# Low-rank and index keys from raw frames in unsplit products, index dots one key head later, 80 own frames instead of 76

**Trace summary.** How to read it: one execution, slowest core, us unless ns; L and a number is a source line. 1 busy time by engine, 2 the same in 40 slices (tenths; PEclk the granted TensorE clock), 3 DMA queues, 4 the chain that set the end, 5 groups by cost and what they waited for, 6 DMA issues and landing times.

```text
span 336.1 us, 4881 instructions; the slowest of 8 cores (329.1 to 336.1 us)
## 1 busy us (share of the span) xinstructions
PE 318.1 (95%) x1893; PEld 246.4 (73%) x1893; DVE 220.7 (66%) x400; ACT 170.2 (51%) x293; POOL 16.1 (5%) x47
## 2 busy tenths in 40 slices
PE   8769999999999999999999989899999999999990
PEld 8658767789536676548886645599999999976660
DVE  1693489999917788567309998544454343679962
ACT  3681541463604974568149865335323224659931
POOL 1011300000100000000001000000000000120000
PEclk9996999999999999999999999999999999999996
DMA  6998573038997004999457979789999999999801
GB/s 125 293 332 236 189 253 126 0 128 258 313 302 252 0 2 159 310 315 318 165 191 259 289 255 329 260 266 309 307 336 331 349 349 348 352 288 314 300 0 37
DMA packets 13191, 80.21 MB, mean 239 GB/s; under 512 B 1708, under 2 KB 1876, under 8 KB 4464
## 3 DMA queue, kind: packets, MB, share of 16 engines
q1 hardware_dynamic: 11696, 74.88, 68.5%
q0 software_dynamic: 1328, 5.01, 4.7%
q10 hardware_dynamic: 144, 0.01, 0.0%
HBM read 78.31 MB, written 1.58 MB: 238 GB/s over the span
## 4 chain that ended last, share of the span: by engine, by line
PE 77%; DVE 7%; DMA 7%; ACT 3%; SPq 2%; issue 1%; DVEq 0%; ACTq 0%
PE ps L1054 29%; DMA slot<-weights 7%; PE ps L1105 5%; PE ps L1100 5%; PE ps L1101 5%; DVE slot_lo L678 5%; PE ps L1139 4%; PE ps L1079 4%; PE ps L1342 3%; PE ps L1067 3%; PE ps L1069 3%; PE ps L1348 3%; ACT row_hi L432 2%; SPq L327 1%; PE ps L1126 1%
## 5 line engine op out<-in xcount | busy, mean ns | idle before, releaser
L678 DVE TENSOR_TENSOR slot_lo<-slot,row_hi 128x1024 fp32r<-128x1024 f32 x73 | 85.9, 1220 | 12.6 <-ACT row_hi L432 12.5
L432 ACT ACTIVATE row_hi<-slot 128x1024 fp32r<-128x1024 f32 x72 | 72.6, 1051 | 23.7 <-DMA slot<-weights 21.6
L1054 PE MATMUL ps<-x1t,slot 128*128 128x76 f32 x704 | 79.0, 275 | 0.0
L1054 PEld LDWEIGHTS ps<-x1t,slot 128*128 128x128 f32 x704 | 78.8, 192 | 0.0
L647 ACT ACTIVATE hc<-hbuf,small_sb 128x76 f32<-128x76 f32 x44 | 16.2, 438 | 31.5 <-DVE hbuf L986 31.5
L1054 PE MATMUL ps<-xn,slot 128*128 128x76 f32 x160 | 20.1, 290 | 2.8 <-DMA slot<-weights 2.8
L1054 PEld LDWEIGHTS ps<-xn,slot 128*128 128x128 f32 x160 | 19.8, 206 | 3.3 <-DMA slot<-weights 3.2
L678 DVE TENSOR_TENSOR hbuf<-ps,root_row 128x304 f32<-128x304 f32 x11 | 5.2, 474 | 21.6 <-PE ps L1054 21.6
L1067 PE MATMUL ps<-xg_hi,row_hi 128*128 128x512 f32 x48 | 19.1, 399 | 0.0
L1069 PE MATMUL ps<-xg_lo,row_hi 128*128 128x512 f32 x48 | 19.0, 395 | 0.0
L996 DVE SCALAR_TENSOR_TENSOR hc<-hbuf,small_sb,hc 128x76 f32<-128x76 f32 x44 | 10.1, 293 | 12.1 <-ACT hc L647 12.1
(11 more groups left out here) (273 smaller groups left out, 541.2 us busy)
## 6 DMA issues: line engine op xcount, KB each, us to landing
slot<-weights SPq DMA_DIRECT2D x67, 1024.0 KB, 8.2
xg<-x_keys_t SPq DMA_DIRECT2D x4, 512.0 KB, 12.0
x_rows_sb<-x_rows POOLq DMA_DIRECT2D x1, 1536.0 KB, 9.2
slot<-weights SPq DMA_DIRECT2D x2, 512.0 KB, 10.1
small_sb<-small SPq DMA_DIRECT2D x1, 624.5 KB, 20.8
gains_sb<-gains POOLq DMA_DIRECT2D x2, 304.0 KB, 9.2
xo<-x_own_t SPq DMA_DIRECT2D x2, 256.0 KB, 4.3
s_in<-state POOLq DMA_DIRECT2D x1, 512.0 KB, 4.9
```

The source lines that it names most:

```text
L432: nc.scalar.activation(row_hi[:, r % HI_SLOTS, :], panels[slot][:, c], ACT.Copy).then_inc(sem("hi_made"), 1)
L678: return nc.vector.tensor_tensor(out, a, b, op)
L1054: ins = pe.matmul(ps[:, BANK[name], w * c:w * c + w], unit(un), x(i), start=(i == 0), stop=(i == k - 1))
```

**Timings so far.**

| what | value |
|---|---|
| median of 3 runs | 338.83 us |
| the profiled execution: its time | 338.24 us |
| its span on the slowest core (core 2) | 336.1 us, granted clock 0.982 of full |
| spans of cores 0 to 7 | 331.5, 330.2, 336.1, 335.1, 335.4, 329.1, 333.8, 335.4 us |
| granted clock of cores 0 to 7 | 0.990, 0.996, 0.982, 0.981, 0.982, 0.993, 0.991, 0.982 |
| core 2, 24 to 32 us: granted clock | 0.60 |
| core 5, 24 to 32 us: granted clock | 1.00 |
| core 2: first product of key head 0 | at 31.75 us |
| core 5: first product of key head 0 | at 26.25 us |
| busy on core 2: TensorE, VectorE, ScalarE | 318.1, 220.7, 170.2 us |

**Reference program.**

```python
def rmsnorm(x, g):
    return x * lax.rsqrt(jnp.mean(x * x, axis=-1, keepdims=True) + EPS) * g

xn = rmsnorm(x, attn_pre_norm)                       # 512 prompt frames (or 64 new ones), width 1024
g_q, g_k, g_v, g_low, g_r, a_q, a_k, a_v, i_q, i_k, i_w, gates = split(xn @ w_in)
log_a = log_sigmoid(g_low @ w_gla_gate_up + b) / 16  # g_low: 16 columns
A = gated_linear_recurrence(g_q, g_k, g_v, log_a)    # 4 heads
I = sum_h(i_w[h] * relu(i_q[h] @ i_k.T))             # index dots, i_k: 64 columns, 4 heads
B = attend(a_q, a_k, a_v, keys=top_k(I))             # 8 query heads, 2 key heads
x = x + rmsnorm((sig(g_a) * (A @ Wa) + sig(g_b) * (B @ Wb)) @ w_out)
x = x + rmsnorm(conv_ffn(rmsnorm(x)))                # up 1024 -> 5632, width-3 conv, gelu gate, down
```

**Change tried.** Index keys and low-rank inputs (`il`): the gain of the norm is multiplied into the weights (`il_gained`, one VectorE operation), and eight f32 products take the raw frames as they arrive, in place of 24 products of split weights and split frames. The remainder of the frames overwrites the raw ones only after those products have read them. `iq` follows behind `il`, and its second panel is loaded in two halves. ScalarE rounds the core's own frames first. The sum of squares is taken behind key head 0, the index dots behind key head 1, and the head weights are turned within head 1. The warm-up products between the frames are gone. QN is rounded up to a multiple of 16: 80 instead of 76, so that each core computes 78 frames of its own and two of halo; QO falls from 52 to 48.

```diff
--- before.py
+++ after.py
@@ -43,7 +43,7 @@
 IW_AT = LOW_AT[0] + 24
 IL_WIDTH = LOW_AT[1] + RANK
 N = P
-QN = -(-SEQ // (CORES - 1)) + HALO
+QN = -(-(-(-SEQ // (CORES - 1)) + HALO) // 16) * 16
 QO = N - QN
 OWN = QN - HALO
 FIRST = [(SEQ - OWN) * c // (CORES - 2) for c in range(CORES - 1)] + [0]
@@ -52,7 +52,7 @@
 MID = N // 2
 KT = SEQ // P
 ENDS = (HALO + DEC, QN)
-WARM_UP, WARM_AGAIN, WARM_FRAMES = 20, 6, 4
+WARM_UP, WARM_AGAIN = 20, 6
 KEEP_WARM = {"x1t0": 2}
 LATE_ROWS = 4
 GROUPS = KF // 2
@@ -85,12 +85,12 @@
 
 
 ROW = 8
-SECTIONS = [(name, dict(UNIT_COUNTS)[name] // ROW) for name in ("il", "gk", "ak", "av", "ga", "gb", "gv", "wb", "wa", "out", "down")]
+SECTIONS = [(name, dict(UNIT_COUNTS)[name] // ROW) for name in ("gk", "ak", "av", "ga", "gb", "gv", "wb", "wa", "out", "down")]
 ROW0 = {name: sum(c for _, c in SECTIONS[:i]) for i, (name, _) in enumerate(SECTIONS)}
 ROW_UNIT = [UNIT0[name] + ROW * i for name, c in SECTIONS for i in range(c)]
 
-ROW_ENDS = {ROW0["gk"] + h: f"gk{h}" for h in range(GH)} | {ROW0[name]: name for name in ("il", "ak", "av")}
-ROW_ENDS |= {ROW0[name] + c - 1: name + "1" for name, c in SECTIONS if name not in ("il", "gk", "ak", "av")}
+ROW_ENDS = {ROW0["gk"] + h: f"gk{h}" for h in range(GH)} | {ROW0[name]: name for name in ("ak", "av")}
+ROW_ENDS |= {ROW0[name] + c - 1: name + "1" for name, c in SECTIONS if name not in ("gk", "ak", "av")}
 HI_SLOTS = 6
 
 EARLY = {GROUPS - HI_SLOTS // 2 + i: (2 * i, 2 * i + 2) for i in range(HI_SLOTS // 2)}
@@ -189,6 +189,7 @@
         xo_rows, y = at("xo_rows", [QN, D], r_a + 12 * D), at("y_sb", [QN, D], r_a + 12 * D)
         sq = at("sq", [P, KD, SEQ], r_sq)
         relus = at("relus", [P, IH, SEQ], r_relus)
+        il_gained = at("il_gained", [P, ROW * P], r_relus)
         lg = at("lg", [P, QH, SEQ], r_l)
         gla_hi, gla_lo = at("gla_hi", [P, KD, QN], r_l, F32R), at("gla_lo", [P, KD, QN], r_l + 4 * D, F32R)
         mg_hi, mg_lo = at("mg_hi", [P, KD, QN], r_l + 8 * D, F32R), at("mg_lo", [P, KD, QN], r_l + 12 * D, F32R)
@@ -326,7 +327,9 @@
             for q in range(4):
                 sp.dma_start(xg[:, 2 * q:2 * q + 2, N:], xt_d[:, 2 * q:2 * q + 2, :]).then_inc(sem(f"xt{q}_loaded"), 16)
             sp.dma_start(panels[0][:, iq_half], stream_d[0][:, iq_half]).then_inc(slot_loaded[0], 16)
-            for j in range(1, PANELS):
+            sp.dma_start(panels[1][:, il_half], stream_d[1][:, il_half]).then_inc(sem("iq_loaded"), 16)
+            sp.dma_start(panels[1][:, iq_half], stream_d[1][:, iq_half]).then_inc(slot_loaded[1], 16)
+            for j in range(2, PANELS):
                 if j == 3:
                     sp.dma_start(small[:, SMALL_FIRST:], small_d[:, SMALL_FIRST:]).then_inc(sem("small_loaded"), 16)
                 if PREVIOUS[j] is not None:
@@ -442,25 +445,24 @@
             act.wait_ge(sem("gpre_loaded"), 16)
             inverse_root(rso[:, :], "ssq_own", N, sem("rso_ready"))
 
-            act.wait_ge(sem("il_loaded"), 16)
-            nc.scalar.activation(row_hi[:, 0, :], panels[0][:, 0:ROW * P], ACT.Copy).then_inc(sem("hi_made"), 1)
+            act.wait_ge(sem("xo_gained"), 1)
+            nc.scalar.activation(xg_hi[:, :, 0:N], xg[:, :, 0:N], ACT.Copy).then_inc(sem("own_hi_made"), 1)
             for q in range(4):
                 act.wait_ge(sem(f"xt{q}_loaded"), 16)
                 for k in (2 * q, 2 * q + 1):
                     nc.scalar.activation(xg_hi[:, k, N:], xg[:, k, N:], ACT.Copy, scale=sm("gpre")[:, k:k + 1]).then_inc(sem("xg_hi_made"), 1)
                 nc.scalar.activation(sq[:, 2 * q:2 * q + 2, :], xg[:, 2 * q:2 * q + 2, N:], ACT.Square, scale=D ** -0.5).then_inc(sem("sq_ready"), 1)
-            act.wait_ge(sem("xo_gained"), 1)
-            nc.scalar.activation(xg_hi[:, :, 0:N], xg[:, :, 0:N], ACT.Copy).then_inc(sem("own_hi_made"), 1)
             hi("gk", 0, 2)
             filled(act, "iq")
             nc.scalar.activation(iq[:, :, :], blocks("iq", IH // 2, QN), ACT.Copy).then_inc(emptied("iq"), 1)
             inverse_root(rs[:, :], "ssq", SEQ, sem("rs_ready"))
-            act.wait_ge(sem("small_loaded"), 16)
-            hi("gk", 2, GH)
+            hi("gk", 2, 3)
+            act.wait_ge(sem("kidx_ready"), 1)
+            nc.scalar.activation(il_high[ID:2 * ID, :], il[0:ID, :], ACT.Copy).then_inc(sem("il_high_ready"), 1)
             act.wait_ge(sem("xn_ready"), 2)
             nc.scalar.activation(xn_hi[:, :, :], xn[:, :, :], ACT.Copy).then_inc(sem("xn_hi_made"), 1)
-            act.wait_ge(sem("kidx_ready"), 1)
-            nc.scalar.activation(il_high[ID:2 * ID, :], il[0:ID, :], ACT.Copy).then_inc(sem("il_high_ready"), 1)
+            act.wait_ge(sem("small_loaded"), 16)
+            hi("gk", 3, GH)
             filled(act, "iw")
             nc.scalar.activation(iw[:, :], ps[0:QN, BANK["iw"], IW_AT - LOW_AT[0]:IW_AT - LOW_AT[0] + IH], ACT.Copy, scale=IDX_SCALE)\
                 .then_inc(emptied("iw"), 1)
@@ -703,23 +705,29 @@
                 c = slice(KD // 2 * q, KD // 2 * q + KD // 2)
                 tt(xn[:, c, :], xg[:, c, 0:N], rso[:, :].unsqueeze(1).to_broadcast([P, KD // 2, N]), ALU.mult).then_inc(sem("xn_ready"), 1)
 
+            dve.wait_ge(sem("il_loaded"), 16)
+            tt(il_gained[:, :].rearrange("p (k c) -> p k c", k=KD), panels[0][:, 0:ROW * P].rearrange("p (k c) -> p k c", k=KD),
+               sm("gpre").unsqueeze(2).to_broadcast([P, KD, P]), ALU.mult).then_inc(sem("il_gained"), 1)
             filled(dve, "low_own")
             nc.vector.tensor_copy(low_own[ID:IL_WIDTH, :], ps[ID:IL_WIDTH, BANK["low_own"], 0:N]).then_inc(emptied("low_own"), 1)
-            lo("il", 0, 1)
+            dve.wait_ge(sem("own_hi_made"), 1)
+            tt(xg_lo[:, :, 0:N], xg[:, :, 0:N], xg_hi[:, :, 0:N].bitcast(F32), ALU.subtract).then_inc(sem("own_lo_made"), 1)
             for q in range(4):
                 dve.wait_ge(sem("sq_ready"), q + 1)
+                if q < 3:
+                    dve.wait_ge(sem("frames_read"), q + 1)
+                else:
+                    filled(dve, "il")
                 frames_lo(2 * q)
                 frames_lo(2 * q + 1)
                 if q == 3:
-                    dve.wait_ge(sem("own_hi_made"), 1)
-                    tt(xg_lo[:, :, 0:N], xg[:, :, 0:N], xg_hi[:, :, 0:N].bitcast(F32), ALU.subtract).then_inc(sem("own_lo_made"), 1)
+                    lo("gk", 0, 1)
                 ins = tt(sq[:, 2 * q, :], sq[:, 2 * q, :], sq[:, 2 * q + 1, :], ALU.add)
             link(ins)
             tt(sq[:, 0, :], sq[:, 0, :], sq[:, 2, :], ALU.add)
             link(tt(sq[:, 4, :], sq[:, 4, :], sq[:, 6, :], ALU.add))
             tt(sq[:, 0, :], sq[:, 0, :], sq[:, 4, :], ALU.add).then_inc(sem("sq_summed"), 1)
-
-            lo("gk", 0, 1)
+            lo("gk", 1, 2)
             dve.wait_ge(sem("rs_ready"), 1)
             filled(dve, "il")
             tt(il[0:IL_WIDTH, :], ps[0:IL_WIDTH, BANK["il"], :], rs[0:IL_WIDTH, :], ALU.mult).then_inc(emptied("il"), 1)
@@ -737,7 +745,7 @@
                     link(nc.vector.max(m8, score[:, :]))
                     link(nc.vector.match_replace(score[:, :], m8, score[:, :], TAKEN))
 
-            lo("gk", 1, GH)
+            lo("gk", 2, GH)
 
             dve.wait_ge(sem("admit_loaded"), 32)
             emptied_by(dve, "iw", 1)
@@ -1177,26 +1185,32 @@
             close_bank("low_own", ins)
 
             open_bank("il")
-            pe.wait_ge(sem("hi_made"), 1)
-            lo_made(pe, ROW0["il"])
+            pe.wait_ge(sem("il_gained"), 1)
             for k in range(KD):
-                if k == KD - 2:
-                    project("iq", UNIT0["iq"], 2, queries, w=QN)
-                pe.wait_ge(sem("xg_hi_made"), k + 1)
-                pe.matmul(bank("il"), row_hi[:, 0, P * k:P * k + P], xg_hi[:, k, N:], start=(k == 0), stop=False)
-                pe.matmul(bank("il"), panels_lo[0][:, P * k:P * k + P], xg_hi[:, k, N:], start=False, stop=False)
-                if k in (1, 3):
-                    warm("ssq", WARM_FRAMES)
-            for k in range(KD):
-                xg_lo_made(pe, k)
-                ins = pe.matmul(bank("il"), row_hi[:, 0, P * k:P * k + P], xg_lo[:, k, N:], start=False, stop=(k == KD - 1))
+                pe.wait_ge(sem(f"xt{k // 2}_loaded"), 16)
+                ins = pe.matmul(bank("il"), il_gained[:, P * k:P * k + P], xg[:, k, N:], start=(k == 0), stop=(k == KD - 1))
+                if k in (1, 3, 5):
+                    ins.then_inc(sem("frames_read"), 1)
             close_bank("il", ins)
+
+            open_bank("iq")
+            for c, loaded in enumerate((slot_loaded[0], sem("iq_loaded"))):
+                pe.wait_ge(loaded, 16)
+                for k in range(KD):
+                    un = UNIT0["iq"] + KD * c + k
+                    w = panels[c][:, P * (un % PANEL):P * (un % PANEL) + P]
+                    ins = pe.matmul(ps[:, BANK["iq"], QN * c:QN * c + QN], w, queries(k), start=(k == 0), stop=(k == KD - 1))
+                    last_use(un, ins)
```

(10 more changed lines are left out.)

**After the run.** New time over old: 0.984, so faster.

The changed kernel takes 333.81 us (median of 4 runs, 332.82 to 334.04), beside 338.57 us (338.03 to 339.14) for the kernel before on the same chip: ratio 0.984, 95% interval 0.980 to 0.988, or 4.8 us less. The profiled execution took 332.82 us, with a span of 330.8 us on its slowest core, core 1; before it was 336.1 us on core 2.

The account below looks back on a forecast made before the run. The prediction took TensorE as almost never idle on the slowest core, with a badly filled stretch before key head 0. It summed 338.8 - 6.4 - 2.0 = 330.4, said 330.8 us for possible clock loss, range 327.5 to 334.8.

Parts of the forecast that it names:

- head start: Before key head 0 on the slowest core: its first product starts at about 25.3 instead of 31.75, 6.4 us earlier.
- The index dots: One key head later in order, yet 4.8 us earlier on the span's clock, and the VectorE top-k rounds with them.
- I expect them to shift whole: Stages behind, paced by TensorE and a ring that refills as slots free, should move by the full 6.4 us.
- loss of clock: Half clock before key head 0 should go; some core may still lose its clock, so 330.8 instead of 330.4 us.
- 80 columns are free: In the projections, 80 columns should cost nothing over 76: 0.111 us per record looks like the pace of 128-column weight loads.
- The way to the other side: Head start lost, 80-column products cost 5.1 us more, tail returns 2 us: 341.9 us; chance of slower 0.04.
- The tail: Stores at the end: 80 rows divide over all 16 transfer engines instead of about 4, worth some 2 us.

**Why the prediction was right in direction and too large by 3 us.**

**The head start came as forecast, and its size was too small.** The prediction let key head 0 start near 25.3 instead of 31.75 on the slowest core; it started at 24.23. It has two causes. The first is shown by a run, the clock: before the change TensorE waited 1.7 to 2.3 us ahead of the low-rank products (for their split weights or the first rounded frames) and 0.5 to 2.8 us for a weight panel, and five cores, those that had waited 1.1 to 2.8 us for that panel, ran 24 to 32 us at a granted clock of 0.60 to 0.79, an average of the half and the full level. With six products of ones put into each of those waits of the kernel before, every core kept 1.00 there and head 0 started at 26.2 to 27.9; with the change it starts at 22.8 to 24.7. The second is counted in the traces and was not run by itself, the order: once the second query panel has landed, the kernel before still had eight query products and 12 of its low-rank products to do, 8 x 0.23 + 12 x 0.235 = 4.7 us; the changed kernel has only the eight query products, 1.8 us. The eight f32 products on raw frames cost more TensorE time (7.1 us) than the 24 split ones would back to back (5.6 us), but they run from 13.2 to 20.1, in time in which TensorE otherwise waited for the frames, for split weights and for the panel. The index dots, forecast 4.8 us earlier, came 5.6 us earlier on the slowest cores (42.38 before, 36.80 after).

**The step that failed was "I expect them to shift whole".** The prediction took all that follows key head 0 as moved by its full head start. The changed kernel waits 2.5 us ahead of key head 2 for the mask rows, and then computes eight products of that head at half clock, 1.5 us more. GpSimd issues the transfers of those rows at 35.1 to 36.6 us, once the head weights are turned (34.8) and the index keys are ready, and the last landed at 42.0, when TensorE had been ready since 39.5. They hold 0.5 to 1.5 KB and took 3.7 to 5.9 us. In the kernel before head 2 started at 47.1 and found the masks there. This is the main reason why the forecast of 8 us became the measured 4.8.

**Why the mask rows came late.** By the traces, neither the head start alone nor the load of the transfer engines accounts for it. In the kernel before the two mask rows of the index and low-rank tile were issued 7.55 us behind the first product of key head 0 on every core, in the changed kernel 11.4 us behind it. The change itself put them back: the sum of squares, from which the index keys follow, is taken behind key head 0 and no longer in its middle, which made the index keys ready 1.9 us later against key head 0, and the head weights, for which GpSimd waits before it issues any mask row, are turned only in key head 1, so that the issue came another 1.9 us behind the index keys. Issued at 24.23 + 7.55 = 31.8, the last of them would have landed near 38.2 by the time that they took there (6.4 us from this issue to the last landing), ahead of the 39.5 at which TensorE was ready; this is an estimate, and no run tried it. Nor did the rows take longer to land than before: the median of the two was 4.3 to 5.6 us over the cores before and 3.9 to 5.3 us after.

**What the wait was worth.** With the wait moved to the place where the masks are used, the kernel took 330.5 us, ratio 0.975, and head 2 started at 39.4, 15.2 us behind key head 0 as in the kernel before (15.3), which is the whole shift that the prediction had assumed. With the wait kept and TensorE fed in it, it took 332.7 us and no core lost its clock in 32 to 60 us. So the main cause of the measured outcome is: 7.5 us won ahead of key head 0, 4.0 of them given back at the new wait and its half clock, and 2.2 us won at the end. With 0.3 us lost between, that is the 5.3 us by which the spans differ. That the time still fell inside the stated range is in part luck: the head start was 1.1 us larger than forecast, and so covered a part of the 4.0 us for which the sum had no term but 0.4 us for a loss of clock.

**Other cores matter too.** The prediction took the slowest core's loss of clock as something that the change would remove. It did, in 24 to 32 us, where all cores then had 1.00. But the clock came down later instead, on five cores. The time is that of the slowest of eight cores, and core 5, which had kept its clock before, gained only 1.5 us at key head 0 (26.25 to 24.71), was 1.7 us behind at `gr` (81.7 to 83.4) and ended at 330.4 instead of 329.1.

**80 columns are free: right.** 128 records of 76 columns took 14.25 us, and of 80 columns 14.25 us. The way to the other side, which priced the added columns at 5.1 us, fell with that.

**The tail: right, 2.0 us forecast and 2.2 measured.** The stores of 76 rows kept the transfer engines busy to 0.2 for 4 us; those of 80 rows to 0.7 for 1.6 us. With 80 rows put alone into the kernel before it took 336.6 us, ratio 0.992 (0.990 to 0.995), and with 76 rows put back into the changed kernel 335.7 us. The Trainium skill, "DMA: Bandwidth & Descriptors", section "Why a DMA increments its semaphore by 16 and not by 1", says that a copy is spread over the largest number of engines, up to 16, that divides the outer dimension of both of its sides. By that rule it is four engines for 76 rows and 16 for 80, and the traces agree: 0.2 of 16 engines, about three, against 0.7, about eleven.

**The clock.** The Trainium skill, "TensorE: Matmul & The Clock Gate", section "What's actually happening", says that the throttled state is the default and activity releases it. The runs agree: products of ones in a wait, results thrown away, kept the clock at 1.00 behind that wait in both kernels that had them.

**Not tried:** the index dots one head later by themselves, the panel loaded in halves by itself, and the f32 low-rank products by themselves. Their shares of the order's 3 us stay open, and so does what the change would take with the mask rows issued as early as before.

**What to carry to other kernels.**

When a change brings a stage forward, list every semaphore that the stages behind it wait for, with the time at which each is set by its own chain, and look at whether the new order puts that chain back. A small transfer that waits for nothing in the old order can be the one that is late in the new, since its time of some 5 us does not shrink with the rest. Put a wait where its data are read, not at the head of the group. Price an idle stretch of TensorE with the half clock that may follow it, and look at all cores, since the slowest sets the time and which one it is changes. Give output tiles a row count that divides by 16 when their store stands at the end.

**What the runs showed of the hardware that was not expected.**

- An idle stretch costs the clock on some cores and not on others of the same run: after waits of 2.5, 1.2, 1.8, 1.4 and 2.5 us cores 1, 4, 5, 6 and 7 fell to half clock, after 1.3, 1.9 and 1.5 us cores 0, 2 and 3 did not.
- A transfer of 1.5 KB took up to 5.9 us to land on a core whose transfer engines were busy for 0.96 of 32 to 44 us. In the kernel before the median of the two such transfers was 4.3 to 5.6 us over the cores, so the time is not new.
